# The last mixer head reordered, and the output projection's first row tile begun inside the mixer

## The chip, the cores and the metric

The kernel runs on one core of one Trainium2 chip. The metric is device time in microseconds (us), the median of several executions. The core's engines work in parallel, each in its own order: PE (TensorE, matrix products), DVE (VectorE), ACT (ScalarE), POOL (GpSimd) and SP (SyncE, which here only issues transfers). They wait for each other on semaphores.

## The reference, cut to what matters

One layer of a streaming encoder for 1024 prompt rows and 64 sample rows (T = 1088), model width 1024, all in float32:

```
q,k,v, hq,hf,hi,hg, gs,gh = split(x @ w_in)          # nine groups of 8 heads x 128 columns
o_sb   = stick_breaking_attention(q, k, v)            # 8 heads
o_hg   = rms_norm(hgrn2(hq, hf, hi)) * hg_norm * silu(hg)
merged = sigmoid(gs) * o_sb + sigmoid(gh) * o_hg      # T x 1024
x      = layer_norm(ALPHA * x + merged @ w_out)       # the output projection
idx, w = route(x)                                     # 8 of 64 experts for each row
x      = layer_norm(ALPHA * x + experts(x, idx, w) + shared_expert(x))
```

HGRN2 is a recurrence with a 128 x 128 state for each head; the kernel computes it in chunks of 128 rows.

## The kernel before, in words

The program is a chain of phases, closed by a barrier of all engines at each end. The *mixer* computes the input projection, attention, HGRN2 and the merge, head after head. The *bridge* computes the output projection, the first layer norm, the routing and the shared expert, row tile after row tile (nine tiles, the last of 64 rows). The *experts* follow in the same phase. Nothing is planned by a program: the order on each engine is the order in which its function is written.

**Products in two parts.** A float32 matrix is rounded to a high part (`split_high`, line 114, on ScalarE) and a low part, the rest (`split_low`, line 119, on VectorE or GpSimd). `split_product` (lines 125 to 127) then makes three matrix products of the parts. One step of the input projection is 8 x 3 = 24 of these for 368 or 352 rows of x; the output projection takes 8 heads x 3 = 24 for each half (512 columns) of a row tile.

**The mixer's order.** For each head TensorE runs `attention(h)` and `hgrn(h)` and puts steps of the input projection (`fill`) between their products. In `hgrn`, `products(cn)` makes the scores of chunk cn (it needs x, which GpSimd multiplies from VectorE's differences and ScalarE's exponentials), VectorE masks and sums them (`scores`), `outputs(cn)` uses the sums and the state of the chunk before, and VectorE's `state(cn)` updates the state. For the last head the list `cuts` puts three steps (gh in three row chunks) in its first slot, two of which come before `products(0)`, and the three of gs behind the first chunks.

**The end of the last head.** Eight 128 x 1024 pieces of `w_out` are loaded into buffers that are free by then (`staged`). ScalarE rounds them (`output_weights`), GpSimd makes the low parts of the first six (`EARLY`), VectorE those of the last two. `silu_gate` and `last_gates` multiply the gates, with the state of chunk 6 behind the first and that of chunk 7 behind the second on VectorE. TensorE's last work are three products with ones (line 560), which sum the squares for the norm. `last_merge` then forms the head's merged rows in gs, and SP writes them to DRAM (`mT_d`, heads x rows).

**The bridge's start.** SP loads row tile 0 of `mT_d` in two halves, ScalarE and VectorE split it, then `project(0, 0)`, `project(0, 1)`, `project(1, 0)` and so on follow on TensorE. The two halves of a tile use PSUM banks 0 and 1; the next tile waits until VectorE has added the bank to the stream's rows (`half`, line 1703, semaphore `sum_done`). After `root` on ScalarE, `scale` on VectorE and `shift` on GpSimd (line 2050) the tile's rows are ready (`y_ready`), and TensorE turns them (line 1529). Each tile's rounding on ScalarE (`high`) stands ahead of an earlier tile's root: `high(2)`, which needs tile 2's transfer and tile 0's products done, ahead of `root(0)`.

## Time and profile before

| what | us |
|---|---|
| median of the three runs shown (2473.97 to 2477.71) | 2474.88 |
| the profiled execution | 2476.97 |
| its span, first to last instruction | 2475.1 |
| PE busy (95% of the span) | 2342.0 |
| DVE busy (57%) | 1422.5 |
| POOL busy (61%) | 1503.5 |
| ACT busy (42%) | 1048.8 |

TensorE is busy in all but a few stretches, at a mean granted clock of 0.982 of full speed. The mixer's phase ends and the bridge begins close to 1390 us. The rows below are read by their start; "idle before" in brackets is the time that the engine waited ahead of the row and the row that released it.

### The profile page before, as it was taken

The numbers are of one execution on the slowest core, as the hardware profiler recorded it, in microseconds if no ns is written. First come the engines' busy times: TensorE is split into PE (matmuls) and PEld (weight loads), VectorE is DVE, ScalarE is ACT, GpSimd is POOL, SyncE is SP. The second block draws the span as 40 slices with busy tenths as digits, with TensorE's granted clock in tenths as the row PEclk, the third lists the DMA queues.
The fourth block names the chain that finished last, engine by engine and source line by source line (L and its number), as shares of the span: only waits on it lengthen the run. The fifth ranks groups of instructions, "written<-read, shape, count | busy, mean of one in ns | idle before, by whom it ended". The sixth has DMA issues, their size and how long they took to land. (4 is left out here: it accounts for less than half of the span.)

```text
span 2475.1 us, 38089 instructions
## 1 busy us (share of the span) xinstructions
PE 2342.0 (95%) x14242; PEld 2116.5 (86%) x14242; DVE 1422.5 (57%) x2534; ACT 1048.8 (42%) x1731; POOL 1503.5 (61%) x1530
## 2 busy tenths in 40 slices
PE   4999999999999999999998699999999999999992
PEld 4889899898998998989987587579999999989982
DVE  7365665755656657557566689724444444455435
ACT  3442634526436246264363322224344444444334
POOL 7355674665646646656476446676666667776643
PEclk9999999999999999999999799999999999999996
DMA  5201111111011111111111432599999999999996
GB/s 178 79 24 44 41 45 57 33 39 49 28 43 48 45 49 37 35 49 36 35 48 69 158 125 86 139 264 305 311 335 326 340 343 344 345 348 351 362 354 207
DMA packets 210721, 380.64 MB, mean 154 GB/s; under 512 B 25810, under 2 KB 132686, under 8 KB 210026
## 3 DMA queue, kind: packets, MB, share of 16 engines
q1 hardware_dynamic: 180346, 302.31, 34.7%
q0 software_dynamic: 30192, 75.89, 12.7%
q8 instruction: 114, 1.87, 0.3%
q14 instruction: 69, 0.57, 0.1%
HBM read 310.78 MB, written 76.41 MB: 156 GB/s over the span
## 5 line engine op out<-in xcount | busy, mean ns | idle before, releaser
L125 PE MATMUL ps<-xTh,w_mix_low 128*128 128x368 f32 (+1 forms) x1728 | 599.3, 347 | 1.4 <-DVE xTl L119 1.4
L126 PE MATMUL ps<-xTl,w_mix_high 128*128 128x368 f32 (+1 forms) x1728 | 569.1, 329 | 0.0
L127 PE MATMUL ps<-xTh,w_mix_high 128*128 128x368 f32 (+1 forms) x1728 | 567.1, 328 | 0.0
L2238 POOL DMA_INDIRECT xg_early<-h_d,tabq_early x304 | 316.6, 1041 | 99.3 <-issue 86.6
L125 PEld LDWEIGHTS ps<-xTh,w_mix_low 128*128 128x128 f32 x1728 | 325.6, 188 | 13.0 <-issue 7.9
L126 PEld LDWEIGHTS ps<-xTl,w_mix_high 128*128 128x128 f32 x1728 | 325.9, 189 | 10.7 <-issue 7.9
L127 PEld LDWEIGHTS ps<-xTh,w_mix_high 128*128 128x128 f32 x1728 | 325.4, 188 | 0.0
L2250 POOL DMA_INDIRECT ys_d<-yo,tab_early x114 | 209.4, 1837 | 181.3 <-DMA ys_d<-yo,tab_early 103.7
L119 POOL TENSOR_TENSOR w_mix_low<-w_mix_raw,w_mix_high 128x1024 fp32r<-128x1024 f32 x72 | 182.3, 2532 | 125.2 <-ACT w_mix_high L114 87.5
L119 DVE TENSOR_TENSOR wdl<-wd_early,wdh 128x2048 fp32r<-128x2048 f32 x62 | 142.1, 2293 | 126.5 <-ACT wdh L114 126.5
L1297 POOL TENSOR_TENSOR x_m<-x_m,kh_m 128x128 f32<-128x128 f32 (+1 forms) x272 | 123.7, 455 | 139.0 <-ACT x_m L844 139.0
L2280 PEld LDWEIGHTS ps<-xgT,wg_early 128*128 128x128 f32 x1376 | 183.2, 193 | 9.7 <-issue 5.1
L2355 ACT ACTIVATE yo<-ps,wcol 128x512 f32<-128x512 f32 x228 | 156.1, 685 | 83.1 <-PE ps L127 40.6
L2280 PE MATMUL ps<-xgT,wg_early 128*128 128x144 f32 (+6 forms) x1376 | 184.9, 294 | 4.3 <-DVE xgT L2385 4.3
L2280 PE MATMUL ps<-xgT,wu_early 128*128 128x144 f32 (+6 forms) x1376 | 182.1, 291 | 0.0
L2280 PEld LDWEIGHTS ps<-xgT,wu_early 128*128 128x128 f32 x1376 | 177.9, 191 | 0.1
L1276 POOL CAST sph_m<-l_m 128x128 fp32r<-128x128 f32 (+3 forms) x112 | 68.4, 610 | 163.9 <-PE ps L610 127.7
L2396 DVE SCALAR_TENSOR_TENSOR yo<-ps,wcol,yo 16x512 f32<-16x512 f32 (+5 forms) x100 | 73.9, 739 | 143.4 <-ACT yo L2355 143.4
L1108 DVE TENSOR_TENSOR pm_m<-ps,masks 128x1024 f32<-128x1024 f32 (+1 forms) x72 | 83.2, 1156 | 120.0 <-PE ps L668 120.0
L1297 POOL TENSOR_TENSOR x_m<-x_m,hq_m 128x128 f32<-128x128 f32 (+1 forms) x272 | 143.4, 527 | 0.0
L114 ACT ACTIVATE hTh<-hT 128x256 fp32r<-128x256 f32 x64 | 26.7, 418 | 263.7 <-DVE hT L2419 263.7
L1112 DVE TENSOR_REDUCE aT_m<-pm_m 128x128 f32<-128x1024 f32 (+1 forms) x72 | 136.4, 1894 | 2.5
(379 smaller groups left out, 4967.2 us busy)
## 6 DMA issues: line engine op xcount, KB each, us to landing
wd_early<-in_w_exp_down SPq DMA_DIRECT2D x64, 1024.0 KB, 12.5
wg_early<-in_w_exp_gate SPq DMA_DIRECT2D x82, 512.0 KB, 6.8
wu_early<-in_w_exp_up SPq DMA_DIRECT2D x82, 512.0 KB, 11.9
w_mix_raw<-in_w_in SPq DMA_DIRECT2D x72, 512.0 KB, 3.8
wg<-in_w_exp_gate SPq DMA_DIRECT2D x42, 512.0 KB, 6.9
wu<-in_w_exp_up SPq DMA_DIRECT2D x42, 512.0 KB, 11.8
xg_early<-h_d,tabq_early POOLq DMA_INDIRECT x316, 6.8
mT_d<-gs_m SPq DMA_DIRECT2D x8, 544.0 KB, 2.7
```

The costliest lines, as they stand in the source:

```text
L119: return dve.tensor_tensor(lo, x, hi.bitcast(F32), ALU.subtract)
L125: pe.matmul(out, ll, rh, start=start, stop=False)
L126: pe.matmul(out, lh, rl, start=False, stop=False)
L127: return pe.matmul(out, lh, rh, start=False, stop=stop)
L1108: dve.tensor_tensor(pm[:m, j % 2, 0:s, 0:m], pp, masks[:m, 0:s, 0:m], ALU.mult).then_inc(masked, 1)
L1112: dve.tensor_reduce(aT[:m, j % 2, 0:m], pm[:m, j % 2, 0:s, 0:m].rearrange("p l t -> p t l"), AX.X, ALU.add).then_inc(a_done, 1)
L1297: pool.tensor_tensor(xs, xs, seg(q, LEVELS[i], side), ALU.mult).then_inc(x_done, 1)
L2238: pool.indirect_dma_start(out=xg[:, b, g, :], out_offset=None, in_=h2_d[:, :].rearrange("t (q n) -> (t q) n", q=4), in_offset=bass.Indirec ...
L2250: pool.indirect_dma_start(out=ys_d[:, :], out_offset=rows_of(e, j, m), in_=yo[:m, b, j, :], in_offset=None, compute_op=ALU.add, bounds_che ...
L2280: mm = pe.matmul(ps[:, bank[e % 2], f * cap:(f + 1) * cap], raw[e % DEEP][:, k, f * P:(f + 1) * P], xT[:, e % 2, k, 0:cap], start=k == 0, ...
L2355: act.activation(yo[:m, b, j, q * 512:(q + 1) * 512], ps[part, DB[n], :], ACT.Copy, scale=wcol[part, b, j:j + 1]).then_inc(y_ready, 1)
L2396: dve.scalar_tensor_tensor(out=out, in0=ps[:c2, DB[2 + q], :], scalar=wcol[:c2, b, 1:2], in1=out, op0=ALU.mult, op1=ALU.add).then_inc(y_me ...
```

## The change

Five things change.

1. *Last head, TensorE.* All three gh steps and the first gs step come ahead of `products(0)`; the other two gs steps come behind `products(1)` and `products(3)`.
2. *Last head, VectorE.* `state(6)` and `state(7)` come ahead of `silu_gate` and `last_gates`, and the product into gh comes before that into gs. ScalarE's squares wait only for the first of the two.
3. *Weights.* GpSimd makes the low parts of four pieces of `w_out` in place of six, and the fourth waits until both gate products are done. VectorE makes those of the last four. ScalarE's roundings are spread over the chunks.
4. *Tile 0.* SP loads the rows of tile 0 for the seven finished heads into a free buffer (`older`, 128 x 896); ScalarE and VectorE split them in the mixer, the last head's 128 columns at its end. Behind the products with ones TensorE makes the products of tile 0 for the first six heads (`FIRST`): 6 heads x 2 halves x 3 = 36. The two last heads (12 products) stay in the bridge.
5. *Bridge.* The buffers of the mixer's weights hold the merged rows' tiles. Tile 1 is the one that is loaded and split in two halves at the start, and tile 2's transfer is issued without waiting for a tile's low part.

VectorE at the end of the last head, before: the masks (pm) and sums (aT) of chunks 7 and 8, the gate products into hg, gs and gh, the states.

```order
L1131 SCALAR_TENSOR_TENSOR states_m<-states_m,eb_m,ps 128x128
L1108 TENSOR_TENSOR pm_m<-ps,masks 128x1024
L1112 TENSOR_REDUCE aT_m<-pm_m 128x128
L967 TENSOR_TENSOR hg_m<-hg_m,tmp_m 128x1088
L1131 SCALAR_TENSOR_TENSOR states_m<-states_m,eb_m,ps 128x128
L1108 TENSOR_TENSOR pm_m<-ps,masks 64x7x64
L1112 TENSOR_REDUCE aT_m<-pm_m 64x64
L972 TENSOR_TENSOR gs_m<-gs_m,osbT_m 128x1088
L973 TENSOR_TENSOR gh_m<-gh_m,hg_m 128x1088
L1131 SCALAR_TENSOR_TENSOR states_m<-states_m,eb_m,ps 128x128 x2
```

And now:

```order
L1152 SCALAR_TENSOR_TENSOR states_m<-states_m,eb_m,ps 128x128
L1129 TENSOR_TENSOR pm_m<-ps,masks 128x1024
L1133 TENSOR_REDUCE aT_m<-pm_m 128x128
L1152 SCALAR_TENSOR_TENSOR states_m<-states_m,eb_m,ps 128x128
L1129 TENSOR_TENSOR pm_m<-ps,masks 64x7x64
L1133 TENSOR_REDUCE aT_m<-pm_m 64x64
L1152 SCALAR_TENSOR_TENSOR states_m<-states_m,eb_m,ps 128x128
L986 TENSOR_TENSOR hg_m<-hg_m,tmp_m 128x1088
L991 TENSOR_TENSOR gh_m<-gh_m,hg_m 128x1088
L992 TENSOR_TENSOR gs_m<-gs_m,osbT_m 128x1088
L1152 SCALAR_TENSOR_TENSOR states_m<-states_m,eb_m,ps 128x128
L119 TENSOR_TENSOR w_mix_high<-lsa_m,w_mix_high 128x896
```

The states of chunks 6 and 7 have moved ahead of all three gate products, and the low part of tile 0's seven heads stands between the last state and the merge.

TensorE at the seam, before: the last chunk's outputs (vi, ke), the products with ones, the phase's end (line 99), and tile 0's first products in the bridge.

```order
L697 MATMUL ps<-vi_m,ke_m 128x128
L560 MATMUL ps<-hg_m,ones 128x368 x2
L560 MATMUL ps<-hg_m,ones 128x352
L99 UNCONDITIONAL_BRANCH
L1506 UNCONDITIONAL_BRANCH
L125 MATMUL ps<-xTh,mTl 128x512
L126 MATMUL ps<-xTl,mTh 128x512
L127 MATMUL ps<-xTh,mTh 128x512
```

And now (w_mix_high holds tile 0's two parts, mTs tile 1's):

```order
L701 MATMUL ps<-vi_m,ke_m 128x128
L564 MATMUL ps<-hg_m,ones 128x368 x2
L564 MATMUL ps<-hg_m,ones 128x352
L125 MATMUL ps<-xTh,w_mix_high 128x512
L126 MATMUL ps<-xTl,w_mix_high 128x512
L127 MATMUL ps<-xTh,w_mix_high 128x512
...
L99 UNCONDITIONAL_BRANCH
L1529 UNCONDITIONAL_BRANCH
L125 MATMUL ps<-xTh,w_mix_high 128x512
...
L125 MATMUL ps<-xTh,mTs 128x512
L126 MATMUL ps<-xTl,mTs 128x512
```

Tile 0's products for six heads have moved ahead of the phase's end; behind it 12 are left before tile 1's begin.

SP's queue at the bridge's start, before: mTo are merged rows, y the stream's rows.

```order
L1446 DMA mTo<-mT_d 128x4x128
L1447 DMA mTo<-mT_d 128x4x128
L1456 DMA y<-xn_d 128x1024
L1449 DMA mTo<-mT_d 128x8x128
L1456 DMA y<-xn_d 128x1024
L1462 DMA gcol<-in_ln_g 128x1024
L1463 DMA bcol<-in_ln_b 128x1024
L1464 DMA wr<-in_w_router 128x8x64
L1465 DMA rb<-in_router_bias 128x64
L1467 DMA tok_d<-fill 128x326
L1449 DMA mTo<-mT_d 128x8x128 x2
```

And now (w_mix_raw are merged rows):

```order
L1470 DMA w_mix_raw<-mT_d 128x4x128
L1471 DMA w_mix_raw<-mT_d 128x4x128
L1480 DMA y<-xn_d 128x1024 x2
L1485 DMA gcol<-in_ln_g 128x1024
L1486 DMA bcol<-in_ln_b 128x1024
L1487 DMA wr<-in_w_router 128x8x64
L1488 DMA rb<-in_router_bias 128x64
L1490 DMA tok_d<-fill 128x326
L1473 DMA w_mix_raw<-mT_d 128x8x128 x2
```

The two halves are tile 1's now; the whole tile that stood between the two transfers of y is gone, and tile 2's comes first behind tok_d's.

The diff, cut to its core:

```diff
+        w_raw, w_high = msb("w_mix_raw", [P, 2, KT, P]), msb("w_mix_high", [P, 2, KT, P], F32R)
...
-        self.raw = self.stack.enter_context(self.nc.sbuf_tensor(self.name + "_raw", [P, 2, KT, P], F32))
-        self.high, self.low = (self.stack.enter_context(self.nc.sbuf_tensor(self.name + n, [P, 2, KT, P], F32R))
-                               for n in ("_high", "_low"))
+        self.low = self.stack.enter_context(self.nc.sbuf_tensor(self.name + "_low", [P, 2, KT, P], F32R))
         return self
...
+FIRST = 6
...
-                cuts = [3, 1, 1, 1, 0, 0, 0, 0, 0, 0]
+                cuts = [4, 1, 0, 1, 0, 0, 0, 0, 0, 0]
...
-            EARLY = 6
+            EARLY = 4
+            older = lsa[:, 0:(HEADS - 1) * P].rearrange("p (k n) -> p k n", n=P)
...
+                sp.wait_ge(m_out, 16 * (HEADS - 1))
+                sp.wait_ge(pd, PD * HEADS)
+                sp.dma_start(older, mT_d[:, 0:HEADS - 1, 0:P]).then_inc(row_in, 16)
...
-                    fill((lo, hi - 1))
+                    held = hi - 1 if h < HEADS - 1 else hi
+                    fill((lo, held))
                     products(0)
-                    fill((hi - 1, hi))
+                    fill((held, hi))
...
+                pe.wait_ge(row_low, 1)
+                for k in range(FIRST):
+                    pe.wait_ge(*((wo_low, k + 1) if k < EARLY else (wo_rest, k - EARLY + 1)))
+                    for b in range(2):
+                        if k == b == 0:
+                            pe.wait_ge(masked, NT * HEADS)
+                        split_product(pe, ps[:, b, :], w.high[:, 0, k, :], w.high[:, 1, k, :], woh[:, k, b * 512:(b + 1) * 512],
+                                      wol[:, k, b * 512:(b + 1) * 512], k == 0, False)
...
-                            output_weights(0, 3)
+                            output_weights(0, 2)
...
-                        if h == HEADS - 1 and cn == 7:
-                            output_weights(3, 5)
+                        if h == HEADS - 1 and cn >= 5:
+                            output_weights(cn - 3, cn - 2)
...
+                        if h == HEADS - 1 and cn == 3:
+                            act.wait_ge(row_in, 16)
+                            act.wait_ge(mm_done, projected)
+                            split_high(act, w.high[:, 0, 0:HEADS - 1, :], older).then_inc(row_high, 1)
                     if h == HEADS - 1:
-                        output_weights(5, EARLY)
+                        output_weights(6, HEADS - 1)
...
-                act.wait_ge(g_done, 2 * HEADS)
+                act.wait_ge(g_done, 2 * HEADS - 1)
...
-                output_weights(EARLY, HEADS)
+                act.wait_ge(merged, HEADS)
+                split_high(act, w.high[:, 0, HEADS - 1, :], gs[:, 0:P]).then_inc(row_high, 1)
+                output_weights(HEADS - 1, HEADS)
...
                     dve.wait_ge(sg_done, 4 * HEADS)
+                    dve.tensor_tensor(gh[:, :], gh[:, :], hg[:, :], ALU.mult).then_inc(g_done, 1)
                     dve.tensor_tensor(gs[:, :], gs[:, :], osbT[:, :], ALU.mult).then_inc(g_done, 1)
-                    dve.tensor_tensor(gh[:, :], gh[:, :], hg[:, :], ALU.mult).then_inc(g_done, 1)
...
                 def last_merge():
                     h = HEADS - 1
+                    dve.wait_ge(row_high, 1)
+                    split_low(dve, w.high[:, 1, 0:HEADS - 1, :], older, w.high[:, 0, 0:HEADS - 1, :]).then_inc(row_low, 1)
                     dve.wait_ge(g_done, 2 * HEADS)
...
-                        if cn == 6:
-                            if h + 1 < HEADS:
-                                silu_queries(h + 1)
+                        if cn == 6 and h + 1 < HEADS:
+                            silu_queries(h + 1)
                             silu_gate(h)
+                        state(cn)
                         if cn == 7 and h == HEADS - 1:
+                            silu_gate(h)
                             last_gates()
-                        state(cn)
...
-                    split_low(dve, wol[:, k, :], staged[k], woh[:, k, :]).then_inc(wo_low, 1)
+                    split_low(dve, wol[:, k, :], staged[k], woh[:, k, :]).then_inc(wo_rest, 1)
+                dve.wait_ge(row_high, 2)
+                split_low(dve, w.high[:, 1, HEADS - 1, :], gs[:, 0:P], w.high[:, 0, HEADS - 1, :]).then_inc(row_low, 1)
...
+                                if k == 3:
+                                    pool.wait_ge(g_done, 2 * HEADS)
...
-        mT = sb("mTo", [P, 2, HEADS, P])
-        mh, ml = (sb(n, [P, 2, HEADS, P], F32R) for n in ("mTh", "mTl"))
+        mT, parts = w_raw, (w_high, sb("mTs", [P, 2, HEADS, P], F32R))
...
-                if t >= 2:
-                    sp.wait_ge(m_low, t - 1)
-                if t == 0:
-                    sp.dma_start(mT[:, 0, 0:HALF, :], mT_d[:, 0:HALF, 0:P]).then_inc(m_first, 16)
-                    sp.dma_start(mT[:, 0, HALF:, :], mT_d[:, HALF:, 0:P]).then_inc(m_in[0], 16)
+                if t >= 3:
+                    sp.wait_ge(m_low, t - 2)
+                if t == 1:
+                    sp.dma_start(mT[:, 1, 0:HALF, :], mT_d[:, 0:HALF, P:2 * P]).then_inc(m_first, 16)
+                    sp.dma_start(mT[:, 1, HALF:, :], mT_d[:, HALF:, P:2 * P]).then_inc(m_in[1], 16)
                     return
                 sp.dma_start(mT[:, t % 2, :, 0:m], mT_d[:, :, t * P:t * P + m]).then_inc(m_in[t % 2], 16)
...
-            m_load(0)
+            m_load(1)
             x_load(0)
-            m_load(1)
...
-                if b == 0 and t == 0:
+                if b == 0 and t == 1:
                     pe.wait_ge(first_low, 1)
-                elif b == 0:
-                    pe.wait_ge(m_low, t + 1)
+                elif b == 0 and t:
+                    pe.wait_ge(m_low, t)
                 if t:
                     pe.wait_ge(sum_done, 2 * (t - 1) + b + 1)
-                for k in range(HEADS):
-                    if b == 0 and t == 0 and k == HALF:
+                for k in range(0 if t else FIRST, HEADS):
+                    if b == 0 and t == 1 and k == HALF:
                         pe.wait_ge(m_low, 1)
-                    mm = split_product(pe, ps[:m, OB[b], :], mh[:, t % 2, k, 0:m], ml[:, t % 2, k, 0:m], woh[:, k, cols(b)],
+                    mm = split_product(pe, ps[:m, OB[b], :], parts[t % 2][:, 0, k, 0:m], parts[t % 2][:, 1, k, 0:m], woh[:, k, cols(b)],
                                        wol[:, k, cols(b)], k == 0, k == HEADS - 1)
...
             def high(t):
                 m = rows(t)
-                if t == 0:
+                if t == 1:
                     act.wait_ge(m_first, 16)
-                    split_high(act, mh[:, 0, 0:HALF, :], mT[:, 0, 0:HALF, :]).then_inc(first_high, 1)
-                    act.wait_ge(m_in[0], 16)
-                    split_high(act, mh[:, 0, HALF:, :], mT[:, 0, HALF:, :]).then_inc(m_high, 1)
+                    split_high(act, parts[1][:, 0, 0:HALF, :], mT[:, 1, 0:HALF, :]).then_inc(first_high, 1)
+                    act.wait_ge(m_in[1], 16)
+                    split_high(act, parts[1][:, 0, HALF:, :], mT[:, 1, HALF:, :]).then_inc(m_high, 1)
                     return
-                act.wait_ge(m_in[t % 2], 16 * (t // 2 + 1))
-                if t >= 2:
-                    act.wait_ge(mm_done, 2 * (t - 1))
-                split_high(act, mh[:, t % 2, :, 0:m], mT[:, t % 2, :, 0:m]).then_inc(m_high, 1)
-
-            high(0)
+                act.wait_ge(m_in[t % 2], 16 * ((t + 1) // 2))
+                act.wait_ge(mm_done, 2 * (t - 1))
+                split_high(act, parts[t % 2][:, 0, :, 0:m], mT[:, t % 2, :, 0:m]).then_inc(m_high, 1)
+
...
-            low(1)
...
```

## Rows read from the trace of the kernel before

**Rows 1.** Windows: start:end, length, busy of each engine, PEclk, DMA share, GB/s.

```profile
1324.00:1354.00 30.00, 29.56 (x206) 29.18 (x206) 22.72 (x45) 6.50 (x12) 17.64 (x36) 0.96 0.00 1
1368.00:1376.00 8.00, 0.00 (x0) 0.00 (x0) 8.00 (x3) 1.75 (x2) 6.57 (x3) 0.66 0.00 0
1376.00:1391.00 15.00, 6.89 (x16) 4.27 (x16) 12.23 (x17) 7.93 (x14) 2.34 (x1) 0.61 0.12 46
```

**Rows 2.** Chain that ended last: start, length, what (in the bridge).

```profile
1420.34 0.87 PE ps L1529 x8
1489.55 7.68 DVE sbm L1738
```

**Rows 3.** Order of time, TensorE: start, length, instruction, [idle before <- releaser].

```profile
1307.44 0.41 PE L125 MATMUL ps<-xTh,w_mix_low 128*128 128x368 f32 x1
1323.36 0.77 PE L664 MATMUL ps<-hq_m,kh_m 128*128 128x128 f32 x2 [7.59 <-POOL x_m L1299]
1376.03 0.79 PE L691 MATMUL ps<-qe_m,states_m 128*128 128x128 f32 x2 [8.08 <-DVE states_m L1131]
1380.94 3.70 PE L560 MATMUL ps<-hg_m,ones 128*128 128x368 f32 x6
1395.59 0.79 PE L125 MATMUL ps<-xTh,mTl 128*128 128x512 f32 x1 [10.94 <-DVE mTl L119]
```

**Rows 4.** Order of time, VectorE, last head of the mixer.

```profile
1326.77 1.23 DVE L1108 TENSOR_TENSOR pm_m<-ps,masks 128x1024 f32<-128x1024 f32 x1 [9.88 <-PE ps L668]
1367.32 8.39 DVE L967 TENSOR_TENSOR hg_m<-hg_m,tmp_m 128x1088 f32<-128x1088 f32 x1
1378.57 1.28 DVE L973 TENSOR_TENSOR gh_m<-gh_m,hg_m 128x1088 f32<-128x1088 f32 x1
1386.53 0.53 DVE L989 TENSOR_TENSOR gs_m<-gs_m,gh_m 128x352 f32<-128x352 f32 x1
1388.11 1.22 DVE L119 TENSOR_TENSOR xTl<-krow_m,xTh 128x1024 fp32r<-128x1024 f32 x1
```

**Rows 5.** Order of time, GpSimd: low parts of w_out's pieces.

```profile
1362.97 4.70 POOL L119 TENSOR_TENSOR xTl<-w_mix_raw,xTh 128x1024 fp32r<-128x1024 f32 x2
1372.24 2.33 POOL L119 TENSOR_TENSOR xTl<-rT_m,xTh 128x1024 fp32r<-128x1024 f32 x1
```

**Rows 6.** Order of time, ScalarE, end of the mixer and start of the bridge.

```profile
1366.92 0.28 ACT L857 ACTIVATE ke_m<-ps 128x128 f32<-128x128 f32 x1
1379.97 1.28 ACT L938 ACTIVATE hg_m<-oT_m 128x368 f32<-128x368 f32 x3
1409.56 1.06 ACT L114 ACTIVATE mTh<-mTo 128x1024 fp32r<-128x1024 f32 x1 [9.51 <-PE ps L127]
```

**Rows 7.** Order of time, SP's queue: issue of the bridge's transfers.

```profile
1391.02 0.38 SPq L1446 DMA_DIRECT2D mTo<-mT_d  x1
1391.99 0.50 SPq L1456 DMA_DIRECT2D y<-xn_d  x1
1392.54 0.60 SPq L1449 DMA_DIRECT2D mTo<-mT_d  x1
1399.70 3.45 SPq L1449 DMA_DIRECT2D mTo<-mT_d  x2
```

**Rows 8.** Transfers issued at 1391.99, 1392.54, 1399.70: count, KB, us to landing.

```profile
y<-xn_d SPq DMA_DIRECT2D x1, 512.0 KB, 5.0
mTo<-mT_d SPq DMA_DIRECT2D x1, 512.0 KB, 6.4
mTo<-mT_d SPq DMA_DIRECT2D x1, 512.0 KB, 7.0
```

**Rows 9.** Order of time: VectorE's half sums of tile 0, GpSimd's finished rows.

```profile
1404.17 0.69 DVE L1703 SCALAR_TENSOR_TENSOR y<-y,ps 128x512 f32<-128x512 f32 x1 [6.47 <-PE ps L127]
1409.58 0.69 DVE L1703 SCALAR_TENSOR_TENSOR y<-y,ps 128x512 f32<-128x512 f32 x1 [3.99 <-PE ps L127]
1415.08 2.40 POOL L2050 TENSOR_TENSOR y<-y,bcol 128x1024 f32<-128x1024 f32 x1 [1.89 <-DVE y L1720]
```

More of the change, by code:

```diff
@@ L331, in wait_evacuated, with mixer @@
             eng.wait_ge(sems[e], need[e])
-def mixer(nc, a, o, xn_d, st, xT, woh, wol, ps, ident, ones, before, trir, cap, masks, lbc, small, mT_d):
+def mixer(nc, a, o, xn_d, st, xT, w_raw, w_high, woh, wol, ps, ident, ones, before, trir, cap, masks, lbc, small, mT_d):
     S = MixerSteps()
@@ L1374, with bridge @@
                      "x_h_high x_h_done x_d_done x_y_ready x_w_ready x_st0 x_st1 x_h2_clear x_y_merged")
-def bridge(nc, block, both, sems, a, ps, ident, ones, before, st, woh, wol, mT_d, xn_d, h2_d, ys_d, tok_d, plan_d, gates_d, only_d, dest_d,
-           picks_d, pairs_d, step_d, limit_d, place, order, early):
+def bridge(nc, block, both, sems, a, ps, ident, ones, before, st, w_raw, w_high, woh, wol, mT_d, xn_d, h2_d, ys_d, tok_d, plan_d, gates_d, only_d,
+           dest_d, picks_d, pairs_d, step_d, limit_d, place, order, early):
     ewg, ewu, ewd, exg, tab, tabw, tb, tbf, twice, tabq = early
@@ L1851, in _ @@
             dve.wait_ge(first_high, 1)
-            split_low(dve, ml[:, 0, 0:HALF, :], mT[:, 0, 0:HALF, :], mh[:, 0, 0:HALF, :]).then_inc(first_low, 1)
+            split_low(dve, parts[1][:, 1, 0:HALF, :], mT[:, 1, 0:HALF, :], parts[1][:, 0, 0:HALF, :]).then_inc(first_low, 1)
             dve.wait_ge(m_high, 1)
-            split_low(dve, ml[:, 0, HALF:, :], mT[:, 0, HALF:, :], mh[:, 0, HALF:, :]).then_inc(m_low, 1)
+            split_low(dve, parts[1][:, 1, HALF:, :], mT[:, 1, HALF:, :], parts[1][:, 0, HALF:, :]).then_inc(m_low, 1)
             dve.wait_ge(pooled, 4)
@@ L2042, in low @@
                 m = rows(t)
-                tile = [x[:, t % 2, :, 0:m] for x in (mT, mh, ml)]
-                pool.wait_ge(m_high, t + 1)
+                tile = [x[:, :, 0:m] for x in (mT[:, t % 2, :, :], parts[t % 2][:, 0, :, :], parts[t % 2][:, 1, :, :])]
+                pool.wait_ge(m_high, t)
                 split_low(pool, tile[2], tile[0], tile[1]).then_inc(m_low, 1)
```

16 lines of the change are left out of this document (8 added, 8 removed).

## The prediction

> **What bounds the kernel now.** I read the stretches by window first, then each engine in order of time around 1300 to 1420 us, then the chain of waits. TensorE is the bound nearly everywhere; the seam between the mixer and the bridge is where it is not. From 1368 to 1376 us it does nothing, and from 1376 to 1391 it is busy for 6.9 of 15 us at a granted clock of 0.61 [rows 1]. Three long waits of TensorE stand there [rows 3]: 7.6 us before the last head's first score product (for GpSimd), 8.1 us before the last full output product (for a state of VectorE), and 10.9 us from the norm's products to the first product of the bridge. Behind the seam the chain runs on TensorE from the first turn at 1420.34 on, later partly on VectorE [rows 2], and every piece of it follows from the turn. So what the seam gives at that turn should arrive at the end.
>
> **Part 1, projection steps ahead of the first score product.** Two steps took 1307.44 to 1315.77, 8.3 us, and then TensorE waited 7.6 [rows 3]. Now four steps stand there: 16.4 us (two are of 352 and 368 columns), to 1323.6, so the product starts 0.3 later than 1323.36, and the wait is gone. Between this product and the last chunk two steps fewer remain (8.3). What is late next is VectorE: each chunk needs a mask product (1.23 us [rows 4]) before the next chunk's products may start, and the moved steps no longer cover that. Following the order chunk by chunk I find waits of 1.1, 0.4, 0.7, 0.9 and 0.7 us, partly made good because the first product no longer runs at half clock: 5.5 us ahead at chunk 6. ScalarE then rounds one tile more (1.05) in front of the sigmoids; the key copy that followed them at 1366.92 [rows 6] comes at 1362.4, 4.5 ahead. Bounds: 0 (VectorE gives all back) to 8.0. The rounding of the seven heads' row costs ScalarE 1 us at about 1348.5, in a stretch in which it is busy for 6.5 of 30 us; its transfer is issued right behind eight weight loads, and all of these are through by 1324 (DMA share 0.00 from there [rows 1]), so it has some 20 us to land. I cost both at nothing; a late landing would hold up the key copies behind it on ScalarE.
>
> **Part 2, the last state ahead of the gate.** The gate product took 8.39 us, another product of its size 1.28; GpSimd ran its five splits without a gap from 1362.97 to 1374.57, and the gate ended 1.1 us behind them [rows 4, 5]. VectorE waits for GpSimd as long as the splits follow on each other. The state stood behind the gate, and TensorE waited 8.1 us. Now the state goes first: the last full outputs start at 1362.9, where they stood at 1376.03. The gate starts at 1364.2. GpSimd's first three splits (3 x 2.35) run from 1357.6 to 1364.6, and the fourth now waits for both gates; so the gate ends at 1365.9 and the two gate products at 1367.2 and 1368.4 (1.28 each), where the second ended at 1379.85 [rows 4]: 11.4 us ahead. Bounds: 0 to 2.4 us worse if another split fits in front.
>
> The Trainium skill ("SBUF — State Buffer", section "Who interferes with whom") states it as an exclusive lock: a VectorE instruction with two SBUF inputs and a GpSimd instruction that reads SBUF block each other for the whole instruction, whichever starts first. The trace's 8.39 us agrees. It speaks against one place of this change: the row's low part stands behind the gates on VectorE, and the same gates release GpSimd's fourth split.
>
> **Part 3, tail of the mixer.** I take that collision as certain: the split starts at 1368.4, takes 2.35, and VectorE's low part of 896 columns (1.22 x 896/1024 = 1.1) ends at 1371.9. Three raw products of the size of a merge product (0.53 [rows 4]): to 1373.5. Squares on ScalarE start at about 1367.6, not 1379.97 [rows 6], so the roots are in time. Six merge products at 0.53: 1376.7, where they ended at 1387.06. Then four weight splits of 1.22 in place of two, and 0.25 for the last head's row: VectorE ends at 1381.7, not 1389.33 [rows 4].
> TensorE has 36 products to do in the meantime: 24 from 1371.9 on, 12 behind VectorE's first two weight splits (1377.9 and 1379.1). 24 took 5.4 us at full clock (from one half sum to the next [rows 9]), so 10.8 at half. At full clock the last ends at 1380.5; if the first 12 are slow, at about 1382; all 36 slow, 1388. I take VectorE's end. From there to the bridge's first transfer it was 1391.02 − 1389.33 = 1.7 us; the last head's output is issued at 1377 and lands before. The bridge starts at **1383.3, 7.7 us earlier**. Bounds: 9.8 (no collision) to 1.2 (all products slow).
>
> **Part 4, start of the bridge.** Times from its first transfer, 1391.02 before [rows 7]. Before: TensorE began at +4.6, ended tile 0 at +18.5 and tile 1 at +29.3, and then turned tile 0, whose rows GpSimd had finished at +26.5 [rows 2, 9]. Now 12 products of tile 0 remain, at most 5.4 us, from about +0.4. Tile 1 uses the same two banks, so it waits for the first half sum: the stream's rows land at +6.0 (0.97 + 5.0 [rows 7, 8]), VectorE does the halves' low parts and its constants until +6.7, and the sum is read at +7.4. This is a new wait of 2 to 4 us. Tile 1 takes 10.8 (13.5 if its first 12 are slow): +18.2 to +20.9.
> But the turn needs tile 0's rows. Its root stands on ScalarE behind the rounding of tile 2; from the start of that rounding to the finished rows it took 1409.56 to 1417.48, 7.9 us [rows 6, 9]. Before, that rounding waited for products; now it waits for its transfer. That landed at +15.7 (8.7 + 7.0); one transfer of 512 KB is gone from the queue ahead of it, worth 1.9 us by the landings of its neighbours (+6.0 and +7.9 [rows 7, 8]), so +14.0. Rows at +21.9: the turn comes at **+21.9 in place of +29.3, 7.4 us**. Bounds: landing at +13 gives +20.9, at +15.7 +23.6, so 8.4 to 5.7.
> The second turn then needs rows that I get at +29.8 with TensorE ready at +30.0; from there TensorE's queue is that of before.
>
> **Sum.** 7.7 + 7.4 = 15.1 us. The profiled execution took 2476.97 (span 2475.1), so 2461.9 of its kind; the median of the runs shown is 2474.88, 2.1 lower, and the forecast for it **2459.8 us**. From the bounds: 6.9 to 18.2 us, 2456.7 to 2468.0.
>
> **Rivals.**
> *TensorE holds the mixer's end.* TensorE's clock was 0.61 on the mean from 1376 to 1391 [rows 1]; if it stays at the lower of its two levels (1.2 GHz) through all 36 products, they end at 1388 and the bridge starts 1.2 us earlier: 8.6 in all, 2466.3. Against it: the 8.1 us idle stretch ahead, in which the clock fell, is gone. 15%.
> *The bridge gives nothing back.* Tile 0's rows, or the half sum, come as late as the old turn, by a later landing or by VectorE being held by GpSimd: only part 3 remains, 2467.2. For it: the new wait on a transfer; against: the queue ahead of it is shorter. 10%.
> *No collision in the tail, or the landing is early.* 17 to 18 us, 2457. 10%.
> *Slower: collisions in the routing.* Behind the turn VectorE's small routing steps share the time with GpSimd's low parts and adds. One already took 7.68 us at 1489.55 [rows 2], against 0.23 for the step itself. Place: the eight tiles' routing between 1420 and 1537, where VectorE later carries the chain. If moved phases bring such hits, each costs 7.4: two cancel the gain (2474.6), three make it 2482. From two on it decides. For it: the early rounding of tiles shifts GpSimd's work; against: from the second turn on everything keeps its distances. Two: 5%; three or more: 4%.
> *The change doesn't do what it says.* The gate still falls behind a GpSimd split because ScalarE's third rounding is late, and the tail keeps its length; then only part 4's gain is left, 2467.5. 8%. And the rest of part 1 to 3 as forecast: 48%.
>
> **Chances.** Forecast 48%; the cases with a smaller gain 33%, with a larger one 10%; no change 5%; slower 4%. Around 0.2% (5 us) is what a measurement here can tell from none: faster 0.91, within 0.05, slower 0.04. The range takes the bounds and a few us of phase behind the turn on either side: **2453 to 2469**.
>
> **What would show it.** Right: the first score product of the last head near 1323.6 with no long wait; the gate at 1.3 to 2 us; the last full outputs near 1363; 36 products between about 1372 and 1382; the first bridge transfer near 1383; a gap of TensorE to the first half sum; the first turn near 1405 and then every later stage 15 us ahead. Wrong: a gate of several us, TensorE's 36 products ending behind VectorE, the turn later than +24, or VectorE steps of 4 to 8 us in the routing that weren't there.

## The result, and the profile after

The changed kernel took **2457.89 us** (median of 4 executions, 2456.60 to 2461.31) beside 2476.23 for the kernel before: a ratio of 0.9928, 95% interval [0.9913, 0.9942]. Two later series gave 0.9921 [0.9906, 0.9936] and 0.9934 [0.9921, 0.9948]. The forecast was 2459.8 in 2453 to 2469, so it was right in sign and size. But one of its two terms was too large and a third was missing, as the experiments show; part of the agreement is luck.

The profiled execution took 2461.31 us (span 2459.6), the slowest of the four. In it the last head already begins some 4 us earlier than before, a lead that grows over the heads in front of it. So I read times from the last head's first projection step: 1303.39 here, 1307.44 before.

TensorE after, in order of time: the last head's first score product, its second, the norm's products, the first and last of tile 0's 36 products in the mixer, the first in the bridge, the first and last of tile 1, the first turn.

```profile
1319.38 0.40 PE L668 MATMUL ps<-hq_m,kh_m 128*128 128x128 f32 x2
1322.67 0.49 PE L668 MATMUL ps<-hq_m,kh_m 128*128 128x128 f32 x2 [1.21 <-DVE pm_m L1129]
...
1364.92 3.96 PE L564 MATMUL ps<-hg_m,ones 128*128 128x368 f32 x6 [1.02 <-ACT hg_m L955]
...
1368.60 0.79 PE L125 MATMUL ps<-xTh,w_mix_high 128*128 128x512 f32 x1
...
1377.04 0.39 PE L127 MATMUL ps<-xTh,w_mix_high 128*128 128x512 f32 x1
1378.96 0.47 PE L125 MATMUL ps<-xTh,w_mix_high 128*128 128x512 f32 x1 [1.53 <-PEq L108]
...
1387.06 0.77 PE L125 MATMUL ps<-xTh,mTs 128*128 128x512 f32 x1 [5.13 <-DVE y L1726]
...
1399.18 0.39 PE L127 MATMUL ps<-xTh,mTs 128*128 128x512 f32 x1
1402.07 1.09 PE L1552 MATMUL ps<-ident,y 128*128 128x128 f32 x8 [2.49 <-POOL y L2071]
```

The three long waits of [rows 3] are gone; two new ones stand in the bridge, 5.1 us for the half sum and 2.5 us for tile 0's rows. In the windows that answer to [rows 1], TensorE's idle 8 us are full, and the granted clock of the next 15 us is 0.89, not 0.61:

```profile
1368.00:1376.00 8.00, 8.00 (x33) 6.16 (x32) 7.90 (x13) 3.15 (x6) 0.00 (x0) 0.91 0.17 70
1376.00:1391.00 15.00, 8.34 (x31) 6.20 (x29) 7.40 (x18) 1.26 (x2) 1.27 (x11) 0.89 0.74 227
```

VectorE after: hg's gate (8.39 us in [rows 4]), the last gate, the low part of tile 0's seven heads, the mixer's last two instructions, the two half sums:

```profile
1361.35 1.28 DVE L986 TENSOR_TENSOR hg_m<-hg_m,tmp_m 128x1088 f32<-128x1088 f32 x1
...
1363.88 1.28 DVE L992 TENSOR_TENSOR gs_m<-gs_m,osbT_m 128x1088 f32<-128x1088 f32 x1
...
1365.34 3.20 DVE L119 TENSOR_TENSOR w_mix_high<-lsa_m,w_mix_high 128x896 fp32r<-128x896 f32 x1
...
1376.44 1.22 DVE L119 TENSOR_TENSOR xTl<-krow_m,xTh 128x1024 fp32r<-128x1024 f32 x1
1377.57 0.29 DVE L119 TENSOR_TENSOR w_mix_high<-gs_m,w_mix_high 128x128 fp32r<-128x128 f32 x1
...
1386.22 0.69 DVE L1726 SCALAR_TENSOR_TENSOR y<-y,ps 128x512 f32<-128x512 f32 x1 [0.64 <-DVE one L1885]
1387.67 0.69 DVE L1726 SCALAR_TENSOR_TENSOR y<-y,ps 128x512 f32<-128x512 f32 x1
```

GpSimd's fourth split, which the gates release, and tile 0's last step; ScalarE's rounding of tile 2 and tile 0's root; SP's first transfer of the bridge, a long issue, and tile 2's transfer (with [rows 5 to 7]):

```profile
1365.24 2.35 POOL L119 TENSOR_TENSOR xTl<-kT_m,xTh 128x1024 fp32r<-128x1024 f32 x1 [5.50 <-DVE gs_m L992]
...
1399.65 2.36 POOL L2071 TENSOR_TENSOR y<-y,bcol 128x1024 f32<-128x1024 f32 x1 [1.89 <-DVE y L1743]
```

```profile
1394.13 1.06 ACT L114 ACTIVATE w_mix_high<-w_mix_raw 128x1024 fp32r<-128x1024 f32 x1 [10.58 <-PE ps L127]
...
1396.50 0.20 ACT L1962 ACTIVATE st<-st 128x1 f32<-128x1 f32 x1
```

```profile
1378.92 0.38 SPq L1470 DMA_DIRECT2D w_mix_raw<-mT_d  x1
...
1382.38 3.72 SPq L1488 DMA_DIRECT2D rb<-in_router_bias  x1
...
1386.94 3.36 SPq L1473 DMA_DIRECT2D w_mix_raw<-mT_d  x2
```

The rounding at 1394.13 is put down to TensorE, whose products had ended at 1381.9. It waits for two things, and the last was tile 2's transfer: issued at 1386.94, it took 7.2 us to land (count, KB, us), so until 1394.1.

```profile
w_mix_raw<-mT_d SPq DMA_DIRECT2D x1, 512.0 KB, 7.2
```

From the head's start, the bridge's first transfer comes at +75.53 (83.58 before) and the first turn at +98.68 (112.90 by the chain). This table has the same for every kernel, worked out from each profiled execution: from the first head's first score product to the last head's first step ("heads"), then from that step to the bridge's first transfer, the first turn, the experts' first product and TensorE's last product ("end").

| kernel | heads | bridge | turn | experts | end | median us | ratio, 95% interval |
|---|---|---|---|---|---|---|---|
| before | 1128.3 | 83.6 | 112.7 | 320.6 | 1125.8 | 2474.7 to 2478.3 | 1 |
| changed | 1123.0 | 75.5 | 98.7 | 311.5 | 1114.1 | 2457.9 | 0.9928 [0.9913, 0.9942] |
| changed, 2nd series | 1123.1 | 75.0 | 97.8 | 308.3 | 1110.9 | 2456.8 | 0.9921 [0.9906, 0.9936] |
| changed, 3rd series | 1123.2 | 75.0 | 98.5 | 308.7 | 1110.9 | 2458.2 | 0.9934 [0.9921, 0.9948] |
| buffers only | 1123.0 | 82.6 | 111.9 | 320.7 | 1122.3 | 2468.8 | 0.9960 [0.9948, 0.9972] |
| head only | 1128.3 | 72.5 | 100.7 | 309.9 | 1111.9 | 2465.0 | 0.9949 [0.9937, 0.9961] |
| head and buffers | 1123.1 | 74.0 | 102.6 | 311.0 | 1114.8 | 2460.8 | 0.9936 [0.9922, 0.9950] |
| no products in the mixer | 1123.3 | 75.6 | 99.4 | 308.9 | 1111.1 | 2456.2 | 0.9911 [0.9899, 0.9924] |
| old projection order | 1123.2 | 82.1 | 105.9 | 318.3 | 1119.1 | 2464.9 | 0.9947 [0.9929, 0.9965] |
| old gate order | 1123.0 | 76.1 | 100.6 | 309.6 | 1112.2 | 2459.5 | 0.9931 [0.9916, 0.9947] |
| split behind the low part | 1123.2 | 75.0 | 97.6 | 305.6 | 1106.9 | 2453.8 | 0.9917 [0.9903, 0.9930] |
| root first | 1123.1 | 74.8 | 96.0 | 305.4 | 1109.6 | 2455.0 | 0.9909 [0.9897, 0.9922] |
| root first, four heads | 1123.4 | 74.9 | 94.0 | 305.0 | 1110.5 | 2455.3 | 0.9919 [0.9904, 0.9933] |
| the same, stream's rows first | 1123.4 | 75.7 | 98.1 | 305.9 | 1107.3 | 2453.7 | 0.9917 [0.9904, 0.9931] |

### The profile page after: what moved, and what is told of

It reads as the page before. It is cut to its first block and busy times, and to the rows that moved or that the text cites. A ratio compares the mean times of both kernels' runs of the same rounds, so it can differ in the third digit from the quotient of the medians.

```text
span 2459.6 us, 38094 instructions
## 1 busy us (share of the span) xinstructions
PE 2341.5 (95%) x14242; PEld 2111.2 (86%) x14242; DVE 1420.5 (58%) x2538; ACT 1049.3 (43%) x1732; POOL 1498.5 (61%) x1527
## 5 line engine op out<-in xcount | busy, mean ns | idle before, releaser
L127 PE MATMUL ps<-xTh,w_mix_high 128*128 128x368 f32 (+3 forms) x1808 | 598.4, 331 | 0.0
L126 PE MATMUL ps<-xTl,w_mix_high 128*128 128x368 f32 (+3 forms) x1808 | 598.4, 331 | 0.0
L126 PEld LDWEIGHTS ps<-xTl,w_mix_high 128*128 128x128 f32 (+1 forms) x1808 | 340.2, 188 | 14.3 <-issue 7.9
L127 PEld LDWEIGHTS ps<-xTh,w_mix_high 128*128 128x128 f32 (+1 forms) x1808 | 339.6, 188 | 4.2
```

The costliest lines, as they stand in the source:

```text
L126: pe.matmul(out, lh, rl, start=False, stop=False)
L127: return pe.matmul(out, lh, rh, start=False, stop=stop)
```

## The experiments

They were run in three series with the kernel before in each: "buffers only", "head only", "no products", "root first"; then "2nd series", "head and buffers", the two old orders; then the rest. The changed kernel itself stood in the last two.

> The changed kernel itself, for a comparison on the same chip as the three beside it. Expected: ratio 0.992 to 0.993 as before, so some 18 us; projection products of 128 x 368 at 330 ns again, since its buffers stand where they did.

> The changed kernel itself again, for a comparison on the same chip as the three beside it: some 18 to 19 us faster than before.

The 2nd series came out so, 19.4 us faster, with the three products at 346, 330 and 330 ns; the 3rd was 16.6 us faster, somewhat less than expected.

**Buffers only.**

```diff
-        mT = sb("mTo", [P, 2, HEADS, P])
-        mh, ml = (sb(n, [P, 2, HEADS, P], F32R) for n in ("mTh", "mTl"))
+        mT, mh, ml = w_raw, w_high, sb("mTs", [P, 2, HEADS, P], F32R)
...
+        w_raw, w_high = msb("w_mix_raw", [P, 2, KT, P]), msb("w_mix_high", [P, 2, KT, P], F32R)
```

> The kernel before with one edit: the buffers w_mix_raw and w_mix_high are taken where the changed kernel takes them and serve the bridge as its tiles' buffers; every instruction keeps its place. In the changed kernel's trace the last head's projection steps began 4.05 us earlier than before, though nothing of the change stands ahead of them: a product of 128 x 368 took 330.1 ns on the mean, 332.4 before. Theory A: the buffers' new place does that. Then these products take 330 ns here, the last head's steps begin near 1303.4 and the time is 4 to 5.5 us shorter than before (ratio 0.998). Theory B: it is a difference between executions. Then 332.4 ns, 1307.4 and no difference in time.

Theory A holds for the heads. Groups of TensorE's products by line and shape from 505 to 990 us (count, busy us, mean ns), and the first score products of two heads, before:

```profile
L125 PE MATMUL ps<-xTh,w_mix_low 128*128 128x368 f32 x426 | 149.1, 350 | 0.0
L126 PE MATMUL ps<-xTl,w_mix_high 128*128 128x368 f32 x426 | 141.4, 332 | 0.0
L127 PE MATMUL ps<-xTh,w_mix_high 128*128 128x368 f32 x426 | 141.4, 332 | 0.0
```

```profile
505.73 0.38 PE L664 MATMUL ps<-hq_m,kh_m 128*128 128x128 f32 x2
...
668.97 0.38 PE L664 MATMUL ps<-hq_m,kh_m 128*128 128x128 f32 x2
```

and with the buffers moved:

```profile
L125 PE MATMUL ps<-xTh,w_mix_low 128*128 128x368 f32 x427 | 147.6, 346 | 0.0
L126 PE MATMUL ps<-xTl,w_mix_high 128*128 128x368 f32 x428 | 141.4, 330 | 0.0
L127 PE MATMUL ps<-xTh,w_mix_high 128*128 128x368 f32 x428 | 141.3, 330 | 0.0
```

```profile
505.08 0.43 PE L663 MATMUL ps<-hq_m,kh_m 128*128 128x128 f32 x2
...
667.61 0.42 PE L663 MATMUL ps<-hq_m,kh_m 128*128 128x128 f32 x2
```

A set of three products is 8 ns shorter and a head takes 162.5 in place of 163.2 us. Over the heads that is 1128.3 − 1123.0 = 5.3 us. The column "heads" parts all kernels by their buffers and by nothing else: "head only", on the old ones, has 1128.3. The time fell by more, 9.5 us between the medians and 8.1 between the two profiled executions; 3.5 of these lie in the experts, which the kernel before began, after a wait of 4.26 us, at a lower clock (last section).

This run also shows that the 8.39 us gate of [rows 4] is not fixed by the order of the work. Gate, state and GpSimd's six splits stand in the old order here, yet the gate took 2.23 us, TensorE waited 1.92 us for the last full outputs in place of 8.08, and a later gate product and GpSimd's splits became long instead:

```profile
1365.69 2.23 DVE L966 TENSOR_TENSOR hg_m<-hg_m,tmp_m 128x1088 f32<-128x1088 f32 x1
...
1371.21 3.43 DVE L972 TENSOR_TENSOR gh_m<-gh_m,hg_m 128x1088 f32<-128x1088 f32 x1
```

```profile
1364.42 2.35 POOL L119 TENSOR_TENSOR xTl<-qT_m,xTh 128x1024 fp32r<-128x1024 f32 x1
1367.24 2.90 POOL L119 TENSOR_TENSOR xTl<-kT_m,xTh 128x1024 fp32r<-128x1024 f32 x1 [0.46 <-ACT xTh L114]
1370.11 3.39 POOL L119 TENSOR_TENSOR xTl<-rT_m,xTh 128x1024 fp32r<-128x1024 f32 x1
```

GpSimd paused for 0.46 us at 1366.8 (it waited for ScalarE's rounding), and the gate ended 1.1 us behind the split before that pause. The bridge came only 1.0 us earlier than before.

**Head only,** and **head and buffers.** The new projection order, states ahead of gates and the weights' new split (the diff's points 1 to 3) in the kernel before; in the second kernel with the buffers too. Tile 0 is left in the bridge:

```diff
-                cuts = [3, 1, 1, 1, 0, 0, 0, 0, 0, 0]
+                cuts = [4, 1, 0, 1, 0, 0, 0, 0, 0, 0]
...
-            EARLY = 6
+            EARLY = 4
...
+                        state(cn)
                         if cn == 7 and h == HEADS - 1:
+                            silu_gate(h)
                             last_gates()
-                        state(cn)
```

> The kernel before with the last head's new order and the weights' new split alone: four projection steps ahead of the first score product, states 6 and 7 ahead of the gates, GpSimd four low parts, VectorE four. Tile 0 stays in the bridge, which is as before, on the buffers of before. My theory: the mixer's end is worth about 8 us and the bridge's new start about 6, and they add. Then VectorE ends some 8 to 9.5 us earlier (it doesn't make tile 0's low parts here), the bridge's first turn still comes 29.3 us behind its first transfer, and the time is 2466.5 to 2468.5 (ratio 0.9965). Rival, the gain sits in the mixer's end alone and the bridge's edits are hidden by the later stages: 2461 to 2463. Rival, the mixer's end gives little without tile 0 (TensorE idles from the norm's products to the bridge and its clock falls, so the bridge's first products take longer than before): 2470 or more.

> The kernel before with the last head's new order, the weights' new split and the new place of the buffers; tile 0 stays in the bridge, which is as before. So it is the changed kernel without tile 0's early part and the bridge's new order. By the two runs so far, the buffers gave 9.5 us of time and the head 13.3, each alone. My theory now: at the first turn they gave 5.2 and 11.8 against 18.1 of the whole change, so tile 0's part is worth only 1 to 2 us: what it gives the bridge (6.2 us to the turn) it costs in the mixer's tail, where VectorE makes its low parts ahead of the merge (about 3 us) and where GpSimd's split stands in the way. Then this kernel is 1 to 3 us slower than the changed one. Rival, the prediction's sum: tile 0's part and the bridge's order are worth 6 to 7.4 us, so this kernel is that much slower. Rival: they are worth nothing or cost something, so this one is as fast or faster.

The head alone was worth more than expected: the bridge came 11.1 us earlier, 8.6 on the new buffers (82.6 − 74.0). With the head's new order the new buffers even cost 1.5 us up to the bridge (74.0 beside 72.5), and most of that is lost at one place: behind the same wait for GpSimd TensorE ran at the full clock on the old buffers and partly at the lower level on the new ones. "Head only" and "head and buffers":

```profile
1352.73 0.49 PE L664 MATMUL ps<-hq_m,kh_m 128*128 128x128 f32 x2 [2.23 <-POOL x_m L1300]
1353.06 1.73 PE L668 MATMUL ps<-x_m 128*128 128x128 f32 x14
```

```profile
1346.55 0.49 PE L663 MATMUL ps<-hq_m,kh_m 128*128 128x128 f32 x2 [2.24 <-POOL x_m L1299]
1346.88 2.85 PE L667 MATMUL ps<-x_m 128*128 128x128 f32 x14
```

The granted clock of the 5 us around them is 1.00 and 0.66. All twelve profiles on the new buffers show these products slow, the two on the old ones do not. Why, no run shows. With buffers and head, tile 0's part and the bridge's new order together are what is left to the changed kernel: in one series 2460.8 − 2456.8 = 4.0 us (the intervals just overlap), between my two theories. The two runs' rows show the exchange. Without tile 0 the bridge starts 1.0 us earlier (+74.0, not +75.0), and its first products then wait until +78.3:

```profile
1379.79 0.80 PE L125 MATMUL ps<-xTh,mTs 128*128 128x512 f32 x1 [12.98 <-DVE mTs L119]
...
1404.03 1.03 PE L1530 MATMUL ps<-ident,y 128*128 128x128 f32 x8
```

So the turn comes 28.6 us behind the bridge's first transfer (1375.40) in place of 22.7: 5.9 us gained, 1.0 lost.

**No products in the mixer.**

```diff
-FIRST = 6
+FIRST = 0
```

> The changed kernel, but with none of tile 0's products in the mixer (FIRST = 0): its rows are still loaded and split there, and all 48 products stand in the bridge. My theory: the bridge's clock is set by transfers (the stream's rows for the half sum, tile 2's rows for the turn), and what pays in tile 0 is that its load and split are done, not the 36 products. Then TensorE begins at the bridge's first transfer, takes the 13.9 us that tile 0 took before, tile 1 ends at about +25 in place of +20.7 us, the turn comes 2 us later than in the changed kernel, and the time is about 2460 (changed kernel 2457.9). Rival, the products' time comes back on the path: 36 products took 8.8 us in the mixer, so 2464 to 2467.

The theory's mechanism holds, and the price is smaller still. The turn came 23.8 us behind the bridge's first transfer (1377.30), 0.6 later than in the first profile of the changed kernel; the time was 2456.2.

```profile
1377.34 0.77 PE L125 MATMUL ps<-xTh,w_mix_high 128*128 128x512 f32 x1 [10.07 <-PEq L108]
...
1401.06 1.03 PE L1552 MATMUL ps<-ident,y 128*128 128x128 f32 x8
```

There is no bracket between these two: 96 products fill the whole stretch in which the changed kernel waits 5.1 and 2.5 us. The 36 products that it does earlier buy waits.

**Old projection order,** and **old gate order,** each undone alone in the changed kernel.

```diff
-                cuts = [4, 1, 0, 1, 0, 0, 0, 0, 0, 0]
+                cuts = [3, 1, 1, 1, 0, 0, 0, 0, 0, 0]
...
-                    held = hi - 1 if h < HEADS - 1 else hi
+                    held = hi - 1
```

> The changed kernel with the old places of the last head's projection steps (two ahead of the first score product). My theory: TensorE waits 7.6 us for GpSimd's x again, gets part of it back because the later steps cover VectorE's masks, and the last chunks come 3.5 to 4.5 us later; all of it arrives at the end: 3.5 to 4.5 us slower than the changed kernel. Rival: VectorE sets the pace of the last head's chunks with either order (it was busy for 23 of 30 us there), so 0 to 1.5 us slower.

The bridge came 7.0 us later and the turn 8.2, the time rose by 8.1 (its executions spread from 2456.7 to 2471.3). Both theories were too small. The profiled execution is the slowest of the six, but the medians differ by as much. The 7.56 us wait is back, and the 14 products behind it took 3.19 us where they took 1.73 in the changed kernel.

```profile
1319.31 0.77 PE L668 MATMUL ps<-hq_m,kh_m 128*128 128x128 f32 x2 [7.56 <-POOL x_m L1322]
```

```diff
+                            silu_gate(h)
                         if cn == 7 and h == HEADS - 1:
-                            silu_gate(h)
                             last_gates()
+                        state(cn)
```

> The changed kernel with the old order of the gates on VectorE: hg's gate ahead of the state of chunk 6, the two other gates ahead of that of chunk 7. My theory: the first gate falls behind GpSimd's three splits and ends near 1365 of the changed kernel's time, the last full outputs come 4 us later, those of the last chunk another 2 to 3, and the norm's products 5 to 6.5 us later; the merge on VectorE waits for them: 5 to 6.5 us slower than the changed kernel. Rival: three splits in place of six block the gate for little, and VectorE's other work fills the wait: 0 to 2 us slower.

Here the rival was nearer: the bridge 1.0 us later, the time 2.7 (the intervals overlap). VectorE's gate and GpSimd's third split show why:

```profile
1356.23 2.89 DVE L986 TENSOR_TENSOR hg_m<-hg_m,tmp_m 128x1088 f32<-128x1088 f32 x1
```

```profile
1355.62 2.36 POOL L119 TENSOR_TENSOR xTl<-qT_m,xTh 128x1024 fp32r<-128x1024 f32 x1
```

The gate meets only the rest of the last of three splits and is 1.6 us longer, not 7.1. So with three splits the order adds little. That the smaller number of splits took the 8.39 us away is likely but not shown: the new order was not run with six splits, and in "buffers only" the gate was short with six and the old order.

**Split behind the low part.**

```diff
-                                    pool.wait_ge(g_done, 2 * HEADS)
+                                    pool.wait_ge(row_low, 1)
```

> The changed kernel, but GpSimd's fourth split waits for VectorE's low part of tile 0's seven heads and not for the gates, so the two no longer meet. In the changed kernel that low part took 3.20 us in place of some 1.1. The prediction's rival was 2 to 3 us for that. My theory now: nothing is gained, because the next thing on VectorE, the merge, waits for the norm's roots (its first product stood at 66.6 us from the last head's start, behind roots that need the norm's products at 61.5 to 65.5), and the split then meets the three raw products: 0, within 0.5 us. Rival: VectorE sets the mixer's end and what it saves arrives: 1.5 to 2.1 us faster than the changed kernel.

The low part fell to 1.08 us, and the split hit the next instruction, three raw products of 1.60 us:

```profile
1364.71 1.08 DVE L119 TENSOR_TENSOR w_mix_high<-lsa_m,w_mix_high 128x896 fp32r<-128x896 f32 x1
1365.71 3.70 DVE L1002 SCALAR_TENSOR_TENSOR gh_m<-gh_m,small,oT_m 128x368 f32<-128x368 f32 x3
```

```profile
1365.88 2.64 POOL L119 TENSOR_TENSOR xTl<-kT_m,xTh 128x1024 fp32r<-128x1024 f32 x1 [6.27 <-DVE w_mix_high L119]
```

The bridge starts at +75.0 as in the changed kernel, so the theory's point holds, by another reason than mine: not the roots, but the moved collision. The time was 4.3 us lower in that series with overlapping intervals. As the bridge starts the same, that cannot have come from the mixer: by the table the lead is 0.9 us at the turn, 3.1 at the experts and 4.0 at the end. Its cause stays open.

**Root first,** then with **four heads,** then with the **stream's rows first.**

```diff
-            high(2)
             root(0)
+            high(2)
...
-            low(2)
             shift(0)
+            low(2)
```

> The changed kernel, but in the bridge tile 0's root stands ahead of tile 2's rounding on ScalarE, and tile 0's last step (shift) ahead of tile 2's low part on GpSimd. In the changed kernel the first turn waited 2.49 us for tile 0's rows, which stood behind the landing of tile 2. My theory: the rows are then ready by about 1394 of the changed kernel's time, the turn follows tile 1's last product at 1399.6 without a wait, and the time is 2 to 2.5 us shorter than the changed kernel's: 2455.5. Rival, a later wait gives it back (VectorE carries the chain in the routing from 1425 on, and its long step of 7.7 us beside GpSimd can move): no difference, 2457 to 2459, or longer by another such step, 2463 or more.

```diff
-FIRST = 6
+FIRST = 4
```

> The changed kernel with tile 0's root ahead of tile 2's rounding and its last step ahead of tile 2's low part (the run before, 2455.0), and with products of four heads of tile 0 in the mixer in place of six, so that TensorE has 24 products in the bridge while it waits for the stream's rows. My theory: the bridge begins 0.4 us earlier (VectorE alone sets its start), TensorE's idle stretch shrinks from 5.4 to 2.6 us, fewer of tile 1's first products run at the lower clock, and the turn comes 1 to 2 us earlier than with six: 2 to 4 us faster than the changed kernel. Rival: the 12 more products in the bridge delay the second half sum, and nothing is gained over six heads.

```diff
-            m_load(1)
             x_load(0)
+            m_load(1)
```

> The kernel with four heads, and in addition SP issues the stream's rows of tile 0 ahead of the two halves of tile 1. My theory: tile 1's first product waits for the half sum, and that for this landing (7.5 us behind the bridge's first transfer); issued first, it lands at about +5 and the halves at +5 to +6.5; tile 1 begins at about +6.7 in place of +8.4, the turn comes at about +18 in place of +21.2, and the time is 3 to 5 us shorter than the changed kernel's: 2452 to 2454. Rival: the halves come as much later as the rows come earlier, and the low part of the first half holds TensorE: no gain over the order with the halves first.

With the root first the turn follows tile 1's last product without a wait, 21.2 us behind the first transfer (1376.56), as expected. With four heads the wait for the half sum is 0.8 us and the turn at +94.0 from the head's start, 4 us ahead of the changed kernel. Yet the time was 2455.3. VectorE's wait for tile 2's stream rows, 14 us behind the turn, became longer. That row, and under it the one of the changed kernel (2nd series):

```profile
1411.42 0.69 DVE L1726 SCALAR_TENSOR_TENSOR y<-y,ps 128x512 f32<-128x512 f32 x1 [8.37 <-DMA y<-xn_d]
```

```profile
1408.11 0.69 DVE L1726 SCALAR_TENSOR_TENSOR y<-y,ps 128x512 f32<-128x512 f32 x1 [4.03 <-DMA y<-xn_d]
```

From the head's start these are +108.0 and +106.4: the transfer did not come earlier with the turn. But that is not where the gain went. By the table the lead over the changed kernel of its series is 4.5 us at the turn, still 3.7 at the experts' first product and 0.4 at the end: it was lost in the experts, some 2 us of it at a lower clock in their first 24 us (last section). The stream's rows first made the turn later (+98.1): as its rival said, tile 1's halves came later, and the half sum stands behind their low parts on VectorE. The three lie 2 to 4 us under the changed kernel of their series or the next, with overlapping intervals of the ratio. Only the last is clear of it when the two are set side by side: its five executions (2453.09 to 2455.18) all lie under the five of the 3rd series (2455.95 to 2460.47). Its turn is 0.4 us earlier and its experts begin 2.7 earlier, so where that gain arises was not found.

## Why the prediction was right, and where it was not

**Part 1** (worth 4.5 us in the prediction). The first score product came at +16.0 as forecast, without a wait. Of the later waits for VectorE, forecast at 1.1, 0.4, 0.7, 0.9 and 0.7, only three are new with this order: 1.21, 0.76 and 0.36 us; the others stand with the old order too. At the place where the prediction took the term, the key copy behind the sigmoids, the first two profiles give 3.9 us (+59.5 before, +55.6 now): near the forecast. With the order alone undone that copy came 7.6 us later and the bridge 7.0. The two answers differ by what the prediction could not see: on the new buffers the old order runs longer at the lower clock behind its waits (key copy at +62.1 in "buffers only", with the order of before). In the kernel as it is now the order is worth 7 us, so the term is too small there.

**Part 2** (the rest of 11.4 us). The gate products took 1.28 us each, and the last ended at +61.8 where it had stood at +72.4, 10.6 earlier: right. Of its two reasons, "now the state goes first" is worth 1.0 us at the bridge by the experiment. The other, fewer splits ahead of the gates, was not tried alone. And the 8.39 us from which the term starts belong to one meeting of VectorE and GpSimd: 2.23 us in "buffers only". There the last gate still ended at +71.5 (+72.4 before), so the term stands although its reason can move from one gate product to the next. Nor does VectorE always wait while splits follow on each other, as the prediction had it: that gate ended at 1374.64 in "buffers only", inside a split that followed without a gap, and GpSimd's splits took 3.4 us there in place of 2.35. Both engines waited.

**Part 3** (7.7 us). Nearly everything came as forecast: the collision (3.20 us for the low part), TensorE's products ending just ahead of VectorE (1377.4 and 1377.9), the bridge's first transfer 8.05 us earlier. Only the step from VectorE's end to that transfer, carried over at 1.7 us, took 1.1. The rival without the collision was no gain of 2 to 3 us: the split only hits the next instruction. The Trainium skill ("SBUF — State Buffer", section "Who interferes with whom") says that a VectorE instruction with two SBUF inputs contends with a GpSimd instruction that reads SBUF. The 3.70 us agree with it: moving the split freed nothing here, since VectorE's next instruction has two SBUF inputs as well.

**Part 4** (7.4 us) gave 6.2: the turn at +23.15 behind the bridge's first transfer, forecast +21.9. The half sum stood at +7.3 (+7.4) and tile 1 ended at +20.6 (+18.2 to +20.9). The mis-sized term is the landing of tile 2, which I had at +14.0 because a transfer was gone ahead of it: it came at +15.2. SP issued it at +8.0, only 0.7 earlier than before (+8.7); the long issue ahead of it (1382.38) took 3.72 us, 3.12 before. And from issue to landing it took 7.2 us, no less than the 7.0 of [rows 8]: the shorter queue did not bring the 1.9 us. The 36 products' earlier place, on which the prediction had TensorE's start in the bridge rest, is worth 0.6 us at the turn.

**The sum** of 15.1 us was 14.2 at the turn, and 14.8 at the end in the 2nd and 3rd series (1125.8 − 1110.9). That the end agrees with the turn is luck: between the turn and the experts' first product 2.3 to 4.9 us of the gain were lost in the three profiles, and 2.5 to 2.9 came back in the experts, where the kernel before ran at a lower clock (last section). The first profile lost most. TensorE ran the last 35 us ahead of the experts at a granted clock of 0.80 there, 0.98 before; but the 2nd series has 0.80 too and lost 2.7, so the clock is not the whole of it. **The missing term** is the buffers' new place, which I had passed over: 5.3 us, ahead of everything I looked at. The measured gain, 18.3 us between the medians, is the seam's part plus this one less what was lost on the way; the forecast had neither of the last two. The terms do not add cleanly: buffers alone were 9.5 us and the head alone 13.3, both together 15.5. Part of that is the head's smaller gain on the new buffers, part that the kernel before loses up to 3 us at the experts' start, which either edit alone may win back.

The slower rival did not occur: the long routing step on VectorE, 7.68 us in [rows 2], stands once in both traces.

## What to carry to other kernels

Look at a change's allocations as at its instructions: what moves in memory can change the pace of work that the diff does not touch, so compare stretches ahead of the change first. Undo parts one by one: a wait can vanish for another reason than the edit beside it, and the longest wait of a trace can move to another place when nothing in its order is changed. And before products are moved into an earlier gap, see what the place they leave waits for; here it waited for transfers, and the gap stayed.

## What was not expected of the hardware

The same products of 128 x 368 took 350, 332 and 332 ns or 346, 330 and 330 by the place of buffers; 128 x 352 ones showed no such sum (983 and 983 ns). Which buffer does it, and how, was not tried; five small buffers that were allocated ahead of the two now stand behind them. The Trainium skill ("SBUF — State Buffer", section "Who interferes with whom") lists read ports of TensorE that no other engine shares; by that table a meeting with another engine at a port is no explanation.

The experts' first 24 us ran at a granted clock of 0.87 to 1.00. Windows of the kernel before (after a wait of 4.3 us), of the changed kernel (3rd series, after 2.7) and of the one with root first and four heads (after 3.4):

```profile
1628.08:1652.08 24.00, 24.00 (x131) 23.92 (x132) 7.19 (x7) 3.40 (x5) 19.43 (x19) 0.89 0.89 261
```

```profile
1609.98:1633.98 24.00, 24.00 (x142) 23.44 (x143) 8.10 (x9) 4.96 (x10) 19.46 (x18) 1.00 0.96 288
```

```profile
1608.41:1632.41 24.00, 24.00 (x129) 24.00 (x130) 6.94 (x6) 3.40 (x5) 19.54 (x18) 0.87 0.93 267
```

The last has 13 products fewer than the changed kernel in the same time, some 2 us (13 x 24 / 142), the first 11.
